# Input projection: C and u of both tiles as one group of seven block products

**Trace summary.** How to read it: one execution, slowest core, us unless ns; L and a number is a source line. 1 busy time by engine, 2 the same in 40 slices (tenths; PEclk the granted TensorE clock), 3 DMA queues, 4 the chain that set the end, 5 groups by cost and what they waited for, 6 DMA issues and landing times.

```text
span 2518.2 us, 31109 instructions; the slowest of 8 cores (2512.0 to 2518.2 us)
## 1 busy us (share of the span) xinstructions
PE 2441.7 (97%) x11576; PEld 1104.6 (44%) x11576; DVE 1030.2 (41%) x1559; ACT 642.9 (26%) x1188; POOL 180.5 (7%) x325
## 2 busy tenths in 40 slices
PE   5899999999999999999999999999999999999996
PEld 2344444444444444444444444444444444444442
DVE  4544436444444443112225553664454454300113
ACT  2333334223232331111113333431222222111111
POOL 0000010000000000101100000000000000000110
PEclk9899999999999999999999999999999999999998
DMA  9588479678787877856857635757544554354673
GB/s 212 136 124 133 125 217 208 158 132 144 138 142 140 143 125 167 249 178 190 246 104 133 127 76 192 219 132 127 91 84 84 87 93 89 112 176 155 173 211 100
DMA packets 70435, 369.75 MB, mean 147 GB/s; under 512 B 7696, under 2 KB 10000, under 8 KB 41872
## 3 DMA queue, kind: packets, MB, share of 16 engines
q0 software_dynamic: 47248, 302.53, 56.8%
q1 hardware_dynamic: 23040, 65.23, 8.2%
HBM read 496.19 MB, written 65.54 MB: 223 GB/s over the span
## 4 chain that ended last, share of the span: by engine, by line
PE 92%; DMA 3%; DVE 3%; issue 1%; ACT 1%; SPq 0%; DVEq 0%; ACTq 0%; POOLq 0%
PE bank L74 92%; DMA F<-xt 2%; DVE XG L86 1%; DMA unit<-wst_gu 1%; DVE F L86 1%; ACT tt L77 0%; DVE F L80 0%; DVE unit L80 0%; DVE XG L80 0%; SPq L92 0%; ACT L77 0%; DVE tt L80 0%; DVEq L71 0%; DVEq L218 0%; DVE F L83 0%
## 5 line engine op out<-in xcount | busy, mean ns | idle before, releaser
L74 PE MATMUL bank<-XG,unit 128*128 128x512 bf16 x7840 | 1722.8, 380 | 21.0 <-DMA unit<-wst_gu 7.1
L74 PEld LDWEIGHTS bank<-XG,unit 128*128 128x128 bf16 x7840 | 767.8, 98 | 955.6 <-issue 39.2
L77 ACT ACTIVATE tt<-bank 128x512 f32<-128x512 f32 (+2 forms) x591 | 350.8, 595 | 1325.4 <-PE bank L74 1186.8
L74 PE MATMUL bank<-F,unit 128*128 128x512 bf16 x3072 | 668.9, 379 | 0.0
L74 PEld LDWEIGHTS bank<-F,unit 128*128 128x128 bf16 x3072 | 300.6, 98 | 362.4
L80 DVE TENSOR_TENSOR tt<-tt 128x512 f32<-128x512 f32 (+1 forms) x120 | 83.0, 692 | 569.7 <-ACT tt L77 564.5
L80 DVE TENSOR_TENSOR bank<-bank,tt 128x512 f32<-128x512 f32 x152 | 106.4, 700 | 361.8 <-PE bank L74 361.8
L80 DVE TENSOR_TENSOR unit<-unit 128x1024 bf16<-128x1024 bf16 x304 | 196.2, 686 | 10.0 <-PE bank L74 2.1
L80 DVE TENSOR_TENSOR F<-bank,tt 128x512 bf16<-128x512 f32 x138 | 95.2, 691 | 124.7 <-PE bank L74 99.5
L77 ACT ACTIVATE F<-bank 128x512 f32<-128x512 f32 (+1 forms) x200 | 115.3, 576 | 90.8 <-PE bank L74 90.7
L77 ACT ACTIVATE tt<-F 128x512 bf16<-128x512 f32 x112 | 70.2, 628 | 233.3 <-DVE F L80 147.5
(11 more groups left out here) (40 smaller groups left out, 397.4 us busy)
## 6 DMA issues: line engine op xcount, KB each, us to landing
unit<-wst_gu POOLq DMA_DIRECT2D x92, 1024.0 KB, 9.0
unit<-wd_bf POOLq DMA_DIRECT2D x64, 1024.0 KB, 6.2
unit<-wst_in POOLq DMA_DIRECT2D x32, 1024.0 KB, 12.3
unit<-wo_bf POOLq DMA_DIRECT2D x32, 1024.0 KB, 7.6
unit<-wd_bf POOLq DMA_DIRECT2D x32, 768.0 KB, 4.8
wd_bf<-wst_dn POOLq DMA_DIRECT2D x32, 704.0 KB, 14.4
F<-xt SPq DMA_DIRECT2D x32, 512.0 KB, 8.2
yT<-XG SPq DMA_DIRECT2D x21, 512.0 KB, 10.0
```

The lines of the kernel that those rows point to most:

```text
L74: return self.engine.matmul(out, **kw) if self.engine is not None else Nothing()
L77: return self.engine.activation(**kw) if self.engine is not None else Nothing()
```

**Timings so far.**

| what | before |
| --- | --- |
| time, median of 3 runs | 2520.55 us |
| the profiled execution: own time, span of its slowest core | 2519.84 us, 2518.2 us |
| TensorE (PE) busy | 2441.7 us, 97% of the span, 11,576 matmuls |
| VectorE (DVE) busy | 1030.2 us, 41% |
| ScalarE (ACT) busy | 642.9 us, 26% |
| granted TensorE clock of the cores | 0.987 to 0.992 |
| chain that ended last | PE 92%, DMA 3%, DVE 3% |

**Reference program.**

```python
h    = rms_norm(x, ln_mix_pre)                       # x: (2, 8192, 2048)
proj = einsum("bsd,de->bse", h, w_in)                # w_in: (2048, 4096)
gate_b, gate_c, u, v = split(proj, 4)                # 1024 columns each: 8 heads x 128
y_conv = gate_b * short_conv_causal(gate_c * u, conv_w)   # 3 taps, depthwise
y_conv = rms_norm_plain(y_conv per head)
pooled = multiscale_pool_causal(v)                   # mean of the last 2/4/8/16, minus v
y_pool = rms_norm_plain(einsum("bsgc,gcd->bsgd", pooled, pool_w)) * pool_scale
x = x + rms_norm(concat(y_conv, y_pool) @ w_out, ln_mix_post)
hf = rms_norm(x, ln_ffn_pre)
x = x + rms_norm((silu(hf @ w_gate) * (hf @ w_up)) @ w_down, ln_ffn_post)
```

**Modification.** For heads 2 to 7 the columns C and u and the two tiles form a 2 by 2 block product. The change computes it in seven products of eight matmuls in place of eight (`seven`), with sums of weight blocks made on VectorE (`sums_a`, `fold`), sums of the input made once a pass (`operand_sums`, IT1 to IT4), and partial results copied out by ScalarE and added on VectorE (`ic11`, `ic12`, `ic22`). Tile 0's step of such a head is then the seven products, the statistics between the sixth and the last with v's chain behind them, and B's chain; tile 1's step is v, the statistics and B. The steps of these heads go head by head. The fifth weight buffer holds the weight sums in this stage. The statistics of the last steps and the first two blocks of the output projection are reordered, half of the reload of x is issued later, and some conversions of W_down move. The host lays w_in out in blocks of 8 by 128 columns.

```diff
 N_ACC = 3
-SEQ = [(par, j + dj) for j in range(0, 8, 2) for par in (0, 1) for dj in (0, 1)]
+J0 = 2
+SEQ = [(par, j) for par in (0, 1) for j in range(J0)] + [(par, j) for j in range(J0, 8) for par in (0, 1)]
+TAIL_PAIRS = [6, 7, 0, 1, 2, 3, 4, 5]
...
-        s = next(x for x in turn if x < 4 or st[0] not in ("std", "gu"))
+        s = next(x for x in turn if x < 4 or st[0] not in ("in", "std", "gu"))
         if st[0] == "std" and st[2] == 1:
             s = slot[("std", st[1], 0, STD_P - 1, st[4])]
         slot[st], before[st] = s, holder.get(s)
         holder[s] = st
+        if st[0] == "in":
+            if holder.get(4) != ("isums", st[1]):
...
             return XG[:, lo:lo + 8, :]
...
                 def wv(st, k, col):
-                    return unit(st)[:, :].rearrange("p (k n) -> p k n", n=256)[:, k, col * 128:(col + 1) * 128]
-
-                def halos(s):
-                    b = bank("halo", s)
+                    o = (2 * col + k // 8) * 1024 + (k % 8) * 128
+                    return unit(st)[:, o:o + 128]
...
+                        pool_stats(p, s - 2)
                     if s >= 1:
                         head_stats(p, s - 1)
-                    if s >= 2:
-                        pool_stats(p, s - 2)
+
+                def plain(s, col):
+
+                    par, j = SEQ[s]
+                    name, st, c = cols(s)[col]
+                    b = bank("in", p, s, name)
+                    unit_ready(st)
+                    for k in range(KC):
+                        i = q.matmul(b[:], lhsT=wv(st, k, c), rhs=xg(par, k), start=k == 0, stop=k == KC - 1)
+                    done = [("in", p, s, name)]
+                    if par == 1 and name == "B":
+                        done.append(("unit", "in", p, j, 1))
+                        if j == 7:
+                            done.append(("in_done", p, 1))
+                    i.then_inc(mm.sem, mm.tick(*done))
+
+                def seven(s):
+
+                    j = SEQ[s][1]
+                    st, z = ("in", p, j, 0), j % 2
+                    unit_ready(st)
+                    if p == 0:
+                        halos(s, keep=True)
+                    a = bank("ia", p, j, keep=True)
+                    product(a, quad(st, 0), xgk(0), True, ("iP1", p, j))
+                    b = bank("ib", p, j)
+                    q.wait_ge(dv.sem, dv.at("iS1", p, j))
+                    q.wait_ge(dv.sem, dv.at("iT", p))
+                    product(b, SQ(z, 0), lambda k: IT1[:, k, :], True, ("iP5", p, j))
+                    q.wait_ge(ac.sem, ac.at("is1", p, j))
+                    q.wait_ge(dv.sem, dv.at("iS2", p, j))
+                    product(a, SQ(z, 1), lambda k: IT2[:, k, :], False, ("iP6", p, j))
+                    c = bank("ic", p, j)
+                    product(c, quad(st, 1), xgk(8), True, ("iP2", p, j))
+                    q.wait_ge(ac.sem, ac.at("is5", p, j))
+                    q.wait_ge(dv.sem, dv.at("iS4", p, j))
+                    product(b, quad(st, 0), xgk(24), False, ("iP3", p, j))
+                    q.wait_ge(ac.sem, ac.at("ih2", p, j))
+                    q.wait_ge(dv.sem, dv.at("iT3", p))
+                    product(a, quad(st, 2), lambda k: IT3[:, k, :], False, ("iP7", p, j))
+                    stats(s)
+                    plain(s, 2)
+                    q.wait_ge(dv.sem, dv.at("ic22", p, j))
+                    product(a, quad(st, 3), lambda k: IT4(k, k + 1)[:, 0, :], False, ("in", p, s, "u"), ("unit", "in", p, j, 0))
+                    bank_ring.give("ia", p, j)
+                    plain(s, 3)
+                    if p == 0:
+                        bank_ring.give("halo", s)
+
+                for s in range(16):
+                    if SEQ[s][1] >= J0:
+                        if SEQ[s][0] == 0:
+                            seven(s)
+                        else:
+                            plain(s, 2)
+                            stats(s)
+                            plain(s, 3)
+                        continue
...
                         q.wait_ge(dv.sem, dv.at("mixed", p, par, k))
                         inst = q.matmul(b[:], lhsT=w[:, k, (i % 2) * 128:(i % 2 + 1) * 128], rhs=mixed(par, k),
                                         start=k == 0, stop=k == KC - 1)
-                    inst.then_inc(mm.sem, mm.tick(("out", p, par, i), ("unit", *st)))
-                    if par == 0 and i == 0:
-                        head_stats(p, 15)
-                        pool_stats(p, 14)
+                    if hi == KC:
+                        inst.then_inc(mm.sem, mm.tick(("out", p, par, i), ("unit", *st)))
+
+                if par == 0:
+                    pool_stats(p, 14)
+                    block(0, 0, KC - 2)
+                    block(1, 0, KC - 2)
+                    head_stats(p, 15)
+                    block(0, KC - 2, KC)
+                    block(1, KC - 2, KC)
+                for i in range(KC):
+                    if par == 1 or i >= 2:
+                        block(i, 0, KC)
                     if par == 0 and i == 2:
                         pool_stats(p, 15)
...
+                        if s >= 1:
+                            q.wait_ge(dv.sem, dv.at("cu", p, s - 1))
+                        act(AF.Copy, mov(0), ps("in", p, s, "C")[:], ("C", p, s), ("bank", "in", p, s, "C"))
+                    elif par == 0:
+                        q.wait_ge(mm.sem, mm.at("iP1", p, j))
                         q.wait_ge(dv.sem, dv.at("cu", p, s - 1))
-                    act(AF.Copy, mov(0), ps("in", p, s, "C")[:], ("C", p, s), ("bank", "in", p, s, "C"))
+                        act(AF.Copy, mov(0), ps("ia", p, j)[:], ("is1", p, j))
+                        q.wait_ge(mm.sem, mm.at("iP5", p, j))
+                        act(AF.Copy, Tt[9][:], ps("ib", p, j)[:], ("is5", p, j))
+                        q.wait_ge(mm.sem, mm.at("iP6", p, j))
+                        act(AF.Copy, Tt[6][:], ps("ia", p, j)[:], ("ih2", p, j))
                     if t == 0:
                         q.wait_ge(mm.sem, mm.at("halo", s))
                         if s >= 1:
@@ -723,10 +819,10 @@
                     if p == 1 and s == 0:
                         acc_rsqrt("rs3", 0, 1, Tt[3])
                     E0(s)
+                    if s >= 2:
+                        pools(p, s - 2)
                     if s >= 1:
                         heads(p, s - 1)
-                    if s >= 2:
-                        pools(p, s - 2)
                     E1(s)
 
             def acc_rsqrt(what, p, par, out):
...
                     t = 2 * p + par
-                    q.wait_ge(ac.sem, ac.at("C", p, s))
-                    q.wait_ge(mm.sem, mm.at("in", p, s, "u"))
+                    if j < J0:
+                        q.wait_ge(ac.sem, ac.at("C", p, s))
+                        C, u = mov(0), ps("in", p, s, "u")
+                    elif par == 0:
+                        q.wait_ge(dv.sem, dv.at("ic11", p, j))
+                        C, u = mov(0), ps("ia", p, j)
+                    else:
+                        q.wait_ge(dv.sem, dv.at("ic22", p, j))
+                        C, u = Tt[6], Tt[9]
+                    if j < J0 or par == 0:
+                        q.wait_ge(mm.sem, mm.at("in", p, s, "u"))
                     if s >= 1 and 2 * p + SEQ[s - 1][0] < NTILE - 1:
                         q.wait_ge(ac.sem, ac.at("carry_cu", 2 * p + SEQ[s - 1][0], SEQ[s - 1][1]))
                     if s >= 1:
                         q.wait_ge(dv.sem, dv.at("pp", p, s - 1))
-                    tt(cu[:, 2:2 + TT], mov(0), ps("in", p, s, "u")[:], ALU.mult, ("cu", p, s), ("bank", "in", p, s, "u"))
+                    held = ("bank", "in", p, s, "u") if j < J0 else ("bank", "ia", p, j) if par == 0 else ("cu", p, s)
+                    tt(cu[:, 2:2 + TT], C[:, :], u[:, :], ALU.mult, ("cu", p, s), held)
                     if t == 0:
...
 
+                def sums_a(j):
+                    st, z = ("in", p, j, 0), j % 2
+                    q.wait_ge(unit_at(st).sem, unit_at(st).at(*st))
+                    if j >= J0 + 2:
+                        q.wait_ge(mm.sem, mm.at("iP6", p, j - 2))
+                    tt(SQ(z, 0), quad(st, 2), quad(st, 3), ALU.add, ("iS1", p, j))
+                    own()
+                    tt(SQ(z, 1), SQ(z, 0), quad(st, 0), ALU.subtract, ("iS2", p, j))
+
+                def fold(j):
+
+                    st, z = ("in", p, j, 0), j % 2
+                    q.wait_ge(mm.sem, mm.at("iP1", p, j))
+                    q.wait_ge(dv.sem, dv.at("iS2", p, j))
+                    tt(quad(st, 2), quad(st, 0), quad(st, 2), ALU.subtract, ("iS3", p, j))
+                    own()
+                    tt(quad(st, 0), quad(st, 1), SQ(z, 1), ALU.subtract, ("iS4", p, j))
+                    if j == J0:
+                        if p == 1:
+                            for n in (6, 7):
+                                q.wait_ge(y_out[n].sem, y_out[n].at("y", 0, 1, n))
```

(132 more changed lines are left out.)

20 lines of the change are left out of this document (10 added, 10 removed).

**Forecast.** TensorE was taken to bound the input stage. New waits of 48 us (31, 12 and 5) against 20.9 us saved, the waits discounted a little, gave 2541 us, range 2512 to 2558 us, with 0.70 for slower by over 0.2%.

**After the run.** The kernel now needs 0.55% more time.

The changed kernel takes 2533.43 us (median of 8 runs) against 2520.64 us (8 runs of before on the same chip): a ratio of 1.0055, 95% interval 1.0038 to 1.0071. It is slower by about 13 us. The profiled execution took 2532.54 us, the span of its slowest core is 2531.0 us.

What follows compares the result with a forecast made beforehand.

Steps and rivals of the forecast that it cites:

- the sum's terms: Whole forecast: 48 us of new waits against 20.9 us saved, the waits discounted a little because they hide one another.
- 96 matmuls saved, 20.9 us on the path: Input stage, 8 matmuls from each of 6 heads in two passes: 20.9 us saved, all on the path setting the end.
- VectorE has room on average but its order has not: Next head's third product waits for its weight sums: about 3, 4.5 and 6 us, about 31 us in both passes.
- The pooling matmuls of odd heads have only v's chain as cover now: Odd heads: v's 3.5 us covers VectorE work of 3.9 to 5.4 us; waits 0.5 to 3 us, about 12 us.
- The first group's weights come late with one buffer less: First group's weights, 12.3 us to landing in one buffer less, cost about 5 us.
- The strongest way to the other side: VectorE catches up within each pair of heads, waits shrink to some 8 us: 2508 us; chance of faster 0.22.

**Why the prediction was right, and which terms were off.**

The forecast was slower by 20 us, 2541 us; measured was 2533.4 us, slower by 13 us. The direction came from the right mechanism. Of the sum's terms one was too large, one did not come true, and two were missing, one on each side; these two nearly cancel, so that the total came out close is in part luck.

**The main cause** is that TensorE waits for VectorE and ScalarE, which run their programs in order and come late out of each even head: at head 4 VectorE's product with B starts at 206.19 us where TensorE began the next step at 200.02 us. Over heads 2 to 7 of both passes TensorE sat idle 36.8 us, and its matmuls took 17.7 us more than they would at full clock without waits (355.4 us busy, where plain chains in the same order take 358.6 us with 20.9 us of matmuls more). That is 54.5 us against 20.9 us saved: 33.6 us lost, and with the seven products replaced by plain chains in the same order the kernel took 2499.9 us, 33.5 us less than the changed one.

The seven products of a head are named P1 to P7 in the code and run in the order 1, 5, 6, 2, 3, 7, 4.

- *96 matmuls saved, 20.9 us on the path.* Right: 11,480 matmuls remain of 11,576, and the stage is TensorE's alone when the products are replaced by plain chains (no idle time, clock 1.00).
- *VectorE has room on average but its order has not, so the next odd head's product P3 waits for its weight sums, about 31 us in all.* The mechanism is shown. Moving the scaling of pools and heads and the next weight sums into the gap where VectorE waits for u, with no work taken away, gave 2513.2 us, 20 us less. The wait stands mostly before another product, P6: it needs the copy of the first product, which stands on ScalarE behind the square of the previous step's result. The waits there grew with the pooling window as forecast in pass 0, 1.24, 3.90 and 4.70 us for heads 3, 5 and 7 where 3, 4.5 and 6 us were counted; in pass 1, where the first steps also scale the output of the pass before, they were 3.19, 3.08 and 3.89 us. All waits inside the groups come to 23 us where 31 us were forecast.
- *The pooling matmuls of odd heads have only v's chain as cover now, about 12 us of waits.* Right: 1.17, 1.98 and 2.77 us in pass 0, 0.59, 1.40 and 2.20 us in pass 1, 10.1 us. In a kernel that leaves out all window sums but the first, the two largest of pass 0 fell to 0.36 us. (The first group's 0.84 us and three waits of 0.94 us before B's chains make up nearly all of the rest of the 36.8 us.)
- *The first group's weights come late with one buffer less, about 5 us.* Wrong: TensorE waited 0.84 us for them. They were issued at 94.56 us, 14.4 us before the last step of head 1 ended, and a load lands in 12.2 us; VectorE waited for them instead, 5.34 us. On the other side the missing buffer means four weight loads at the start in place of five, and there the wait for x fell from 6.32 to 2.91 us.
- *Missing: the clock.* The sum priced idle time alone. Behind the longest waits, of 3.1 to 4.7 us, the granted clock fell to 0.50. By the mean clock of the two stretches, 3% below full over 198 us and 4% below over 194 us, that is an estimated 14 us of the 17.7 us. The rest goes with the waits themselves: eight matmuls that stand alone take 1.89 us and sixteen in one row 3.62 us, so each of the 21 restarts costs an estimated 0.16 us.
- *Missing: what else the change moves.* With plain chains the changed order took 21 us less than before. The traces place it: 7.6 us before the end of heads 0 and 1 in pass 0, 9.0 us between the output projection and the feed-forward groups, 1.9 and 2.0 us at the output projection's first blocks. The second is tied to the moved conversions of W_down: with them put back, a wait on the feed-forward weights of 2.8 to 6.5 us is there again on all eight cores, and the time is some 8 us longer. The first goes with the earlier landing of x, and the third with a wait of 2.20 us before the pooling matmuls of the last head, which stands among those blocks in the kernel before and is gone with the changed order and plain chains. No run changes either alone: that the missing fifth load makes the first and the new order of the statistics the third is argued from the traces and not shown.

So waits and slow clock took 54.5 us where 48 us of waits were counted and then discounted, the gain of 21 us was not seen, and the total came out 8 us below the forecast. The strongest way to the other side, that VectorE catches up within each pair of heads, did not happen: even with its work moved into the gap TensorE sat idle 26.7 us over these heads.

**What to carry to other kernels.**

An engine's average room says little when it must do its work in a fixed order: lay out, from the last result it waits for, everything that it does until the next one that TensorE needs, and compare that chain with TensorE's work in between. Here 96 matmuls fewer did not pay, because every group added hand-overs to two engines whose ordered work from one result to the next lasts longer than TensorE's work in between. Work that waits for nothing belongs into the gaps, ahead of work that does. A change that carries reorderings and moved transfers along should be measured with its main idea taken out: here that version, 2499.9 us, was faster than the kernel before and the changed one.

**What the hardware showed unexpectedly.**

In this kernel a wait of 3 to 5 us before a product cost more than itself. After the 4.70 us wait the granted clock was 0.50 until about 280 us and a product of eight matmuls took 3.56 us instead of 1.89 us; over heads 2 to 7 the lower clock took an estimated 14 us on top of 36.8 us of idle time. It is not a matter of the wait's length alone: with the window sums left out a wait of 2.29 us was followed by a product of 3.57 us, and one of 2.30 us by a product of 1.89 us.

A weight buffer less was no loss at the start of the kernel: with four loads of 1 MB in place of five ahead of it, heads 0 and 1 were done at 105.2 to 109.0 us instead of 111.1 to 116.9 us. No run changes the number of loads alone.
